# Value sums and spatial products of a hybrid mixer as 64-column matmuls in the two halves of TensorE's array

### Which function is being tuned?

```python
# A: 8 query heads, 2 key/value heads of 64 channels, window of 128, blocks of 128 tokens
p = jnp.exp(scores - m)
p = p / (jnp.sum(p, axis=-1, keepdims=True) + jnp.exp(sink - m))
o = jnp.einsum('bngrqk,bnkgd->bnqgrd', p.astype(v.dtype), vb)      # 256 keys x 64 channels per kv head
# B: 4 heads of 64 channels, chunks of 128 tokens
f = jnp.einsum('hij,bcjhd->bcihd', w, vc) + bias.T[None, None, :, :, None]
return u * f.reshape(b, s, GMLP_WIDTH)
# C: mean pooling; then x = x + concat(A, B, C) @ W_out
```

### Which lines change?

The values are kept as one matrix of 128 columns, without zeros, written by one copy instead of two. Each value sum is two accumulations with 64 columns of weights, one for each key/value head; one writes partitions 0 to 63, the other 64 to 127, and they alternate. Each spatial product uses its own head's 64 columns and writes its own half of the partitions, so that one addition with the bias replaces two. The scheduler's estimates for the two VectorE steps change with them; those for TensorE do not. The copy of the last block's values between halves, two memsets of zeros and the waits on them follow.

```diff
-            s.op = self.op("dve", "vcopy", s, 2 * t_dve(64), [s.op, self.pads, m.copy and m.copy.op], [bank])
+            s.op = self.op("dve", "vcopy", s, t_dve(128), [s.op, m.copy and m.copy.op], [bank])
...
-        o = self.op("dve", "gbias", (g, 0), t_dve(256), [o, self.bias], [gbank, tg])
-        o = self.op("dve", "gbias", (g, 1), t_dve(256), [o, self.bias], [gbank, tg])
+        o = self.op("dve", "gbias", g, t_dve(256), [o, self.bias], [gbank, tg])
...
-        VP = sb("VP", [128, 10, 2, 128], BF16)
+        VP = sb("VP", [128, 10, 128], BF16)
...
-                for ty in range(2):
-                    for kb in range(2):
-                        ins = e.matmul(gb(s)[:, s.gi * 256:(s.gi + 1) * 256], lhsT=VP[:, s.b - m.base - 1 + kb, ty, :],
+                for kb in range(2):
+                    for ty in range(2):
+                        hs = slice(ty * 64, (ty + 1) * 64)
+                        ins = e.matmul(gb(s)[hs, s.gi * 256:(s.gi + 1) * 256], lhsT=VP[:, s.b - m.base - 1 + kb, hs],
                                        rhs=PTs[:, s.prevs[ty].slots[2], 2 * kb:2 * kb + 2, :].rearrange("p i q -> p (i q)"),
-                                       start=ty == 0 and kb == 0, stop=ty == 1 and kb == 1)
+                                       start=kb == 0, stop=kb == 1)
...
-                    ins = e.matmul(gb(s)[:, h * 128:(h + 1) * 128], lhsT=GVN[:, s.b - m.ob0, (h // 2) * 128:(h // 2 + 1) * 128],
+                    c, hh = h // 2, h % 2
+                    ins = e.matmul(gb(s)[hh * 64:(hh + 1) * 64, c * 128:(c + 1) * 128], lhsT=GVN[:, s.b - m.ob0, h * 64:(h + 1) * 64],
                                    rhs=WT[:, h * 128:(h + 1) * 128], start=True, stop=True)
...
-                for hh in range(2):
-                    ins = e.tensor_copy(out=VP[:, s.b - m.base, hh, hh * 64:(hh + 1) * 64], in_=gb(s)[:, hh * 64:(hh + 1) * 64])
-                ins.then_inc(v_copied.sem, v_copied.tick(s))
+                e.tensor_copy(out=VP[:, s.b - m.base, :], in_=gb(s)[:, 0:128]).then_inc(v_copied.sem, v_copied.tick(s))
...
-                e.tensor_tensor(out=tgb[hh * 64:(hh + 1) * 64, s.slot, :].rearrange("p (c q) -> p c q", c=2),
-                                in0=gb(s)[hh * 64:(hh + 1) * 64, :].rearrange("p (c h q) -> p c h q", c=2, h=2)[:, :, hh, :],
-                                in1=biasB[hh * 64:(hh + 1) * 64, :].rearrange("p (c q) -> p c q", c=2),
-                                op=ALU.add).then_inc(g_bias.sem, g_bias.tick((s, hh)))
+                e.tensor_tensor(out=tgb[:, s.slot, :], in0=gb(s)[:, 0:256], in1=biasB[:], op=ALU.add).then_inc(g_bias.sem, g_bias.tick(s))
```

More of the change, by code:

```diff
@@ L1089, in m_bank @@
                 elif p.kind == "gm":
-                    q.wait_ge(g_bias, (p, 1))
+                    q.wait_ge(g_bias, p)
                 else:
@@ L1519, in vcopy @@
                 q.wait_ge(z_mm, s)
-                q.wait_ge(pads_set, 0)
                 if m.copy is not None:
                     q.wait_ge(kv_moved, m)
-                for hh in range(2):
-                    ins = e.tensor_copy(out=VP[:, s.b - m.base, hh, hh * 64:(hh + 1) * 64], in_=gb(s)[:, hh * 64:(hh + 1) * 64])
-                ins.then_inc(v_copied.sem, v_copied.tick(s))
+                e.tensor_copy(out=VP[:, s.b - m.base, :], in_=gb(s)[:, 0:128]).then_inc(v_copied.sem, v_copied.tick(s))
             def grecip(s):
@@ L1618, in s_over, with gbias @@
                 e.reciprocal(out=sv[:, 12:14], in_=sv[:, 10:12]).then_inc(s_recip.sem, s_recip.tick(s))
-            def gbias(s, hh):
+            def gbias(s):
                 m = s.mix
@@ L1646, in pads @@
                 e.memset(KP[64:128, 0, :], 0.0)
-                e.memset(KP[0:64, 1, :], 0.0)
-                e.memset(VP[:, :, 0, 64:128], 0.0)
-                e.memset(VP[:, :, 1, 0:64], 0.0).then_inc(pads_set.sem, pads_set.tick(0))
+                e.memset(KP[0:64, 1, :], 0.0).then_inc(pads_set.sem, pads_set.tick(0))
             e.memset(epsc[:, 0:1], EPS).then_inc(eps_set.sem, eps_set.tick(0))
@@ L1692, in dve_program @@
                 elif what == "gbias":
-                    gbias(*s)
+                    gbias(s)
                 elif what == "addo":
@@ L1798, in kvcopy @@
                 e.tensor_copy(out=KP[:, 1, 0:128], in_=KP[:, 1, src * 128:(src + 1) * 128])
-                e.tensor_copy(out=VP[:, 0, :, :], in_=VP[:, src, :, :]).then_inc(kv_moved.sem, kv_moved.tick(m))
+                e.tensor_copy(out=VP[:, 0, :], in_=VP[:, src, :]).then_inc(kv_moved.sem, kv_moved.tick(m))
             def carryin(s):
@@ L1856, in gout @@
                 ti = tile_at(m.tiles, s.b)
-                q.wait_ge(g_bias, (s, 1))
+                q.wait_ge(g_bias, s)
                 q.wait_ge(u_gelu, m.uc[1, ti])
@@ L1908, in consts @@
                     q.wait_ge(v_normed, mixers[1].gv[NB - 1])
-                    q.wait_ge(g_bias, (mixers[1].gm[NB - 1], 1))
+                    q.wait_ge(g_bias, mixers[1].gm[NB - 1])
                 e.dma_start(out=vng[:], in_=vng_d[:, l * 256:(l + 1) * 256]).then_inc(vng_in.sem, vng_in.tick(l, 16))
```

### Where does the old version spend its time?

The page is one execution under the profiler, slowest core; times in us unless marked ns, Lnnn a source line. Parts: engine busy times, 40 slices in busy tenths (PEclk is TensorE's granted clock), DMA queues, the critical chain, the costliest instruction groups (busy, mean ns, idle before and its releaser), DMA issues.

```text
span 2400.4 us, 42465 instructions; the slowest of 8 cores (2389.3 to 2400.4 us)
## 1 busy us (share of the span) xinstructions
PE 2332.6 (97%) x13592; PEld 1306.8 (54%) x13592; DVE 1389.4 (58%) x2817; ACT 764.4 (32%) x1739; POOL 763.0 (32%) x1062
## 2 busy tenths in 40 slices
PE   6999999999999999999999999999999999999997
PEld 3566666655555455466665666554454654544444
DVE  4633366866565884833347233757858478566335
ACT  4311255332155332411123111453324543233113
POOL 2200123563124563400123001325644156432111
PEclk9999999999999999999999999999999999999999
DMA  9544444444344554444444344445454454447453
GB/s 220 85 67 67 67 64 73 77 64 81 63 65 81 81 79 82 70 66 70 67 66 71 62 66 67 73 82 80 69 87 76 69 85 80 66 75 147 73 78 98
DMA packets 111575, 189.72 MB, mean 79 GB/s; under 512 B 44288, under 2 KB 78208, under 8 KB 110720
## 3 DMA queue, kind: packets, MB, share of 16 engines
q0 software_dynamic: 66640, 159.93, 42.6%
q1 hardware_dynamic: 44720, 27.08, 4.4%
HBM read 329.83 MB, written 8.39 MB: 141 GB/s over the span
## 4 chain that ended last, share of the span: by engine, by line
PE 87%; DMA 4%; POOL 3%; issue 2%; DVE 2%; ACT 1%; SPq 0%; DVEq 0%; POOLq 0%; ACTq 0%
PE PS L1100 48%; PE PS L1122 24%; PE PS L1150 5%; PE PS L1220 5%; DMA s_PTs<-s_Pm 3%; PE PS L1159 2%; DMA s_X<-xT 1%; PE PS L1174 1%; PE PS L1187 1%; POOL s_accb L1770 1%; ACT s_sqb L1302 1%; DVE s_smb L1600 0%; DMA s_FW<-wgu 0%; POOL s_Pm L1841 0%; POOL s_PTs L1850 0%
## 5 line engine op out<-in xcount | busy, mean ns | idle before, releaser
L1100 PE MATMUL PS<-s_H,s_FW 128*128 128x384 bf16 (+1 forms) x7040 | 1328.2, 348 | 4.0 <-DMA s_FW<-wgu 3.4
L1100 PEld LDWEIGHTS PS<-s_H,s_FW 128*128 128x128 bf16 x7040 | 687.5, 98 | 589.6 <-issue 9.0
L1122 PE MATMUL PS<-s_aT,s_FW 128*128 128x384 bf16 (+3 forms) x3600 | 669.5, 344 | 7.2 <-DVE s_aT L1484 3.6
L1484 DVE TENSOR_TENSOR s_aT<-s_stm,PS 128x384 bf16<-128x384 f32 (+1 forms) x440 | 266.3, 606 | 507.4 <-PE PS L1100 498.5
L1122 PEld LDWEIGHTS PS<-s_aT,s_FW 128*128 128x128 bf16 x3600 | 349.6, 98 | 294.3 <-issue 14.6
L1495 DVE SCALAR_TENSOR_TENSOR s_X<-PS,s_X 128x384 f32<-128x384 f32 (+3 forms) x656 | 388.3, 597 | 183.5 <-PE PS L1122 181.1
L1283 ACT ACTIVATE s_stm<-PS 128x384 f32<-128x384 f32 (+1 forms) x242 | 123.2, 510 | 705.0 <-PE PS L1100 704.5
L1716 POOL DMA_DIRECT2D s_FW<-wdn x128 | 93.6, 731 | 538.9 <-PE PS L1100 529.0
L1711 POOL DMA_DIRECT2D s_FW<-wgu x176 | 98.8, 562 | 483.1 <-PE PS L1122 289.4
L1302 ACT ACTIVATE s_sqb<-s_X 128x768 bf16<-128x768 f32 (+2 forms) x172 | 132.3, 789 | 243.4 <-DVE s_X L1495 116.2
L1285 ACT ACTIVATE s_stm<-PS 128x512 f32<-128x512 f32 (+1 forms) x198 | 111.2, 562 | 268.9 <-PE PS L1100 265.3
(11 more groups left out here) (83 smaller groups left out, 1412.1 us busy)
## 6 DMA issues: line engine op xcount, KB each, us to landing
s_FW<-wgu POOLq DMA_DIRECT2D x176, 512.0 KB, 5.4
s_FW<-wdn POOLq DMA_DIRECT2D x64, 384.0 KB, 4.9
s_FW<-wdn POOLq DMA_DIRECT2D x64, 320.0 KB, 4.5
s_MW<-win POOLq DMA_DIRECT2D x24, 512.0 KB, 5.7
s_MW<-wout POOLq DMA_DIRECT2D x16, 512.0 KB, 5.2
s_X<-xT SPq DMA_DIRECT2D x5, 1536.0 KB, 15.2
out<-s_X SPq DMA_DIRECT2D x6, 768.0 KB, 4.1
out<-s_X SPq DMA_DIRECT2D x6, 512.0 KB, 3.8
```

The source lines that it names most:

```text
L1100: ins = e.matmul(fb(s)[:, 0:n], lhsT=FW[:, s.load.slot, o + k * 128:o + (k + 1) * 128], rhs=H[:, k, s.a0 * 128:s.a1 * 128], start=k == 0, ...
L1122: ins = e.matmul(fb(s)[:, 0:n], lhsT=FW[:, s.load.slot, w0 + j * 128:w0 + (j + 1) * 128], rhs=aT[:, j, l0:l0 + n], start=j == 0, stop=j == ...
L1484: e.tensor_tensor(out=aT[:, s.j, l0:l0 + n], in0=stm[:, s.slot, 0:n], in1=fb(s)[:, 0:n], op=ALU.mult).then_inc(hid_done.sem, hid_done.tick(s))
```

### How fast was the old version?

| what | value |
| --- | --- |
| time, median of 3 runs | 2399.66 us (2398.22 to 2793.58) |
| the profiled execution: time, span of its slowest core | 2401.91 us, 2400.4 us |
| spans of the 8 cores | 2389.3 to 2400.4 us |
| granted TensorE clock, mean of each core | 0.995 to 0.997 |
| TensorE matmuls, busy | 2332.6 us (97% of the span) x13592 |
| weight loads, busy | 1306.8 us (54%) x13592 |
| VectorE, ScalarE, GpSimd, busy | 1389.4, 764.4, 763.0 us (58%, 32%, 32%) |
| the chain that ended last | TensorE 87%, DMA 4%, GpSimd 3%, issue 2%, VectorE 2%, ScalarE 1% |

### Faster or slower?

Run time went down by 0.68%.

The changed kernel takes 2383.06 us (median of 5 runs, 2381.93 to 2388.22), against 2399.66 us before: a ratio of 0.9932, 95% interval 0.992 to 0.9945, some 16 us.

The account below looks back on a forecast made before the run. TensorE was taken to bound the kernel; 18 us from paired halves minus 9 us for shape changes made 9 us less, plus a few us of either sign from the new order. With pairs perhaps overlapping only partly: 2392 us, range 2377 to 2411.

Parts of the forecast that it names:

- the gain of the pairs net of the changes of shape: On TensorE around the value and spatial groups: 18 us gained minus 9 us for shape changes, 9 us less.
- TensorE sets the end, and the VectorE time taken away counts little: TensorE matmuls busy 97% of the span; one bias addition replacing two takes 14 us off VectorE, almost none awaited by TensorE.
- If the halves run a pair side by side, 18 us go: Value matmuls and spatial products hold TensorE 36 us; pairs side by side save half, 18 us, one after the other nothing.
- Each change of the array's shape costs some 55 ns, 9 us in all: Switching the array between whole and halves around value and spatial groups: 55 ns for some 165 changes, 9 us lost.
- The new order adds a few us of either sign: The scheduler's new order of work was to add a few us, faster or slower, to the net gain.
- The way to the slow side, a full drain of 165 ns at every change: Pipeline empties fully at 198 shape changes of 0.165 us, 33 us against the 18 us gained, ending at 2415 us.

### Why the time was within the range, for another reason than predicted

The main cause of the gain is the order of work and not the matmuls. The program's scheduler sorts every engine's instructions by estimated lengths, the change altered its estimates of two VectorE steps (and made one step of two), and the order that came out has fewer waits of TensorE. With the new order alone, and every instruction of the kernel before, the time was 0.9949 of before (interval 0.9936 to 0.9962), 12 of the 16 us of the whole change (0.9932, 0.992 to 0.9945). With the matmuls in halves alone, in the old order, it was 1.0 (0.9991 to 1.001).

The prediction said 2392 us with a range of 2377 to 2411; 2383.06 was measured. The time is in the range by luck: of the sum behind it, the gain of the pairs net of the changes of shape was to be 9 us and is about nothing, and the new order, left at a few us, brought 12. Step by step:

- *TensorE sets the end, and the VectorE time taken away counts little.* Right. All changed instructions in the old order, one copy and one addition instead of two among them, gave 0.9989 (0.9979 to 1.0). The bias additions fell from 66 of 0.42 us to 33 of 0.42, 14 us off VectorE, and all of these instructions together brought some 2.6 us at the end, 5 at the most by the interval; with the new order too the shorter steps add no more than the intervals blur.
- *If the halves run a pair side by side, 18 us go.* About right: the second of a pair starts 3 or 4 ns after the first, where it started 109 ns after it, and the time between starts within the groups fell by 15.6 us; from a pair to the next it is mostly 130 ns, not 109. The Trainium skill, "TensorE: Matmul & The Clock Gate", section "The mechanism", says that matmuls in different tiles overlap and start some 4 ns apart; the trace agrees.
- *Each change of the array's shape costs some 55 ns, 9 us in all.* This term was mis-sized, and with it the net gain: a change costs about 95 ns (the step out of a value group went from 109 to 205 ns, that out of a spatial group from 56 to 152), and over the 182 changes the steps into and out of the groups grew by 15.1 us. Gain and price cancel: TensorE spent 55.1 us around these groups before and 54.5 us after. A group of four value matmuls saves about as much as its two changes cost, and a group of four 128-column spatial products, 0.22 us long before, loses. The Trainium skill, "TensorEngine Tiling (Array Packing)", section "Key Properties", says that changing the tiling mode drains TensorE. The trace shows a price of 95 ns at each change, which would fit; that it is a drain, and not a weight load of about that length which is no longer hidden, no run shows.
- *The new order adds a few us of either sign.* Named, and far too small: this is the other mis-sized term, and the main one. With the order alone 12 of the 16 us are there. TensorE's idle time in front of its matmuls fell from 53.5 to 41.9 us with the order alone, and to 38.6 us with the whole change. One wait shows how: TensorE stood still for 3.26 us for hidden units of the feed-forward that ScalarE and VectorE had put behind the root and the reciprocal of the next norm; in the new order they come first, and the wait is gone. Nothing of the change touches these steps. With fewer waits the granted clock also fell to 0.50 less often, 5 times instead of 23 on the eight cores, and TensorE's busy time went from 2333.0 to 2329.5 us with the order alone.
- *The way to the slow side, a full drain of 165 ns at every change.* It did not happen; the price lay between the 55 and the 165 ns.

Is the new order better because its estimates are truer or shorter? No run says so. With the same two estimates doubled, and the instructions of before, the kernel took 0.9965 (0.9952 to 0.9978); with only the bias addition's estimate shortened 0.9956 (0.994 to 0.9972). So three different disturbances of the order, one of them in the other direction, all gave less time than the old order. That the old order is an unlucky draw, with waits that a list schedule meets or misses by chance, is the reading that fits; it is not shown, as how wide the draws scatter was not measured. What the whole change gains over the order alone, 0.17%, lies within the two intervals and is not settled.

### What carries over to other kernels?

Where a schedule is made from estimates, a change of any estimate can give a new order on every engine, and the three tried here moved the time by 0.35 to 0.5%: run the new order with the old instructions, and the new instructions in the old order, before a gain is put down to the instructions. A matmul form that needs another shape of the array paid at each change of shape here, 95 ns in and 95 ns out, so it wants long runs of that shape; groups of four matmuls between others of the full array earned nothing. And a fall in a group's busy time is no gain by itself: read the starts, from the matmul ahead of the group to the first behind it.

### What was not expected of the hardware?

The change of shape costs the same whatever stands beside it: 96 ns from a 256-column matmul (109 to 205), 96 ns from a 128-column one (56 to 152), 94 ns into a group from a 384-column one (162 to 256), 93 ns from a 512-column one (216 to 309).

What the 95 ns consist of is open. Among whole-array matmuls the load of the next weights starts 1 to 2 ns after the matmul in front (on core 2 of the changed kernel, 452.601 after 452.600 us) and is hidden behind it. At a change it starts 254 ns after the last matmul of the old shape (453.016 after 452.762), and its own matmul 2 ns later. A load that can no longer be hidden, 97 to 108 ns by the records, would explain the price as well as an array that has to run empty; no run here tells them apart.

And a weight load of 64 columns shows no shorter record than one of 128: the groups of weight loads of the changed kernel, busy us and mean ns of one:

```profile
L1173 PEld LDWEIGHTS PS<-s_KP,s_QT 128*128 128x128 bf16 x264 | 22.4, 97 | 22.7 <-issue 11.0
L1187 PEld LDWEIGHTS PS<-s_PTs,s_VP 128*64 128x64 bf16 x264 | 9.7, 108 | 28.7 <-issue 28.7
L1199 PEld LDWEIGHTS PS<-s_WT,s_GVN 128*64 128x64 bf16 x132 | 5.0, 108 | 7.8 <-issue 7.8
```

One load of 64 columns lasts 108 ns, one of 128 columns 97 to 98. The busy time of the value matmuls' loads still fell, from 25.1 to 9.7 us for the same 264, because the loads of the two halves overlap: the four of a group start within 0.03 to 0.06 us, where they started 109 ns apart.
